# The q and k norms of four tiles at once, and half of the S5 output tables in the input jobs

**Profile.** The page is one execution under the profiler, slowest core; times in us unless marked ns, Lnnn a source line. Parts: engine busy times, 40 slices in busy tenths (PEclk is TensorE's granted clock), DMA queues, the critical chain, the costliest instruction groups (busy, mean ns, idle before and its releaser), DMA issues.

```text
span 914.8 us, 17309 instructions; the slowest of 8 cores (905.4 to 914.8 us)
## 1 busy us (share of the span) xinstructions
PE 866.1 (95%) x7168; PEld 717.5 (78%) x7168; DVE 572.4 (63%) x1028; ACT 331.6 (36%) x556; POOL 207.3 (23%) x365
## 2 busy tenths in 40 slices
PE   4899999978899998999999999999999999899998
PEld 3367877745587777788888888888888899889998
DVE  2869879889535786777777755777773213344420
ACT  4355543466753424444442113444442211120000
POOL 2840048888620123111110000111112220000000
PEclk9799999999998997999999999999999999999999
DMA  9834313256425554465565653555552664999940
GB/s 276 293 88 143 116 47 115 59 149 155 101 94 143 162 202 161 139 207 207 207 224 188 233 206 103 207 184 190 182 171 79 239 202 166 306 302 320 320 166 21
DMA packets 44670, 161.76 MB, mean 177 GB/s; under 512 B 6160, under 2 KB 10672, under 8 KB 38192
## 3 DMA queue, kind: packets, MB, share of 16 engines
q1 hardware_dynamic: 44400, 160.05, 53.8%
q10 hardware_dynamic: 192, 0.61, 0.2%
HBM read 158.11 MB, written 0.43 MB: 173 GB/s over the span
## 4 chain that ended last, share of the span: by engine, by line
PE 66%; DVE 3%; DMA 2%; issue 1%; ACT 1%; SPq 0%; ACTq 0%; DVEq 0%
PE pj L1421 41%; PE pj L1408 7%; PE pb L1408 4%; PE pa L1408 4%; PE pj L1725 2%; DMA ada_w<-in_ada_w 2%; PE pj L1439 1%; PE pj L1814 1%; PE pb L1446 1%; DVE w_lo L982 1%; DVE ada_acc L993 1%; PE pn L1822 1%; PE pj L1729 1%; PE pj L1822 1%; PE pj L1650 0%
## 5 line engine op out<-in xcount | busy, mean ns | idle before, releaser
L677 ACT ACTIVATE w_hi<-w_raw 128x1024 fp32r<-128x1024 f32 (+2 forms) x88 | 96.5, 1098 | 263.2 <-PE pj L1421 251.5
L1421 PE MATMUL pj<-h_hi,w_hi 128*128 128x512 f32 x448 | 179.4, 401 | 1.2 <-ACT gpad L919 1.2
L1421 PE MATMUL pj<-h_hi,w_lo 128*128 128x512 f32 x448 | 174.9, 390 | 0.0
L1421 PE MATMUL pj<-h_lo,w_hi 128*128 128x512 f32 x448 | 174.6, 390 | 0.0
L982 DVE TENSOR_TENSOR w_lo<-w_raw,w_hi 128x1024 fp32r<-128x1024 f32 (+2 forms) x88 | 112.6, 1281 | 77.8 <-ACT w_hi L677 77.3
L993 DVE SCALAR_TENSOR_TENSOR ada_acc<-ada_w,cond,ada_acc 128x256 f32<-128x256 f32 x216 | 111.1, 580 | 0.0
L1421 PEld LDWEIGHTS pj<-h_hi,w_hi 128*128 128x128 f32 x448 | 84.2, 188 | 20.9 <-issue 2.8
L1421 PEld LDWEIGHTS pj<-h_hi,w_lo 128*128 128x128 f32 x448 | 84.1, 188 | 18.2
L1421 PEld LDWEIGHTS pj<-h_lo,w_hi 128*128 128x128 f32 x448 | 84.3, 188 | 17.9 <-issue 1.2
L651 POOL TENSOR_TENSOR hid_lo<-hidf,hid_hi 128x512 fp32r<-128x512 f32 x22 | 29.0, 1320 | 284.4 <-ACT hid_hi L924 284.4
L1421 PE MATMUL pj<-hid_hi,w_hi 128*128 128x512 f32 x176 | 70.2, 399 | 0.0
(11 more groups left out here) (322 smaller groups left out, 1542.1 us busy)
## 6 DMA issues: line engine op xcount, KB each, us to landing
ada_w<-in_ada_w SPq DMA_DIRECT2D x40, 1024.0 KB, 6.3
w_raw<-in_ffn_w_gate SPq DMA_DIRECT2D x24, 512.0 KB, 3.6
w_raw<-in_ffn_w_up SPq DMA_DIRECT2D x24, 512.0 KB, 4.2
w_raw<-in_ffn_w_down SPq DMA_DIRECT2D x16, 704.0 KB, 4.4
ring<-in_ffn_w_gate SPq DMA_DIRECT2D x17, 512.0 KB, 7.8
ring<-in_ffn_w_up SPq DMA_DIRECT2D x17, 512.0 KB, 8.4
ada<-in_ada_w SPq DMA_DIRECT2D x8, 1024.0 KB, 25.4
w_raw<-in_ab_w_in SPq DMA_DIRECT2D x16, 512.0 KB, 4.7
```

Source lines behind the costliest of these rows:

```text
L677: nc.scalar.activation(w_hi[u][:, 0:k, :], w_raw[u][:, 0:k, :], ACT.Copy).then_inc(w_hi_ready, 1)
L1421: ins = mm(acc[u], w[u][:, j, :], x(j), start=(i == 0 and p == 0), stop=(i == k - 1 and p == 2))
```

**Old kernel.**

| | before |
|---|---|
| median of 3 runs | 916.73 us |
| the profiled execution | 916.62 us, span 914.8 us |
| PE busy / DVE busy | 866.1 us (95%) / 572.4 us (63%) |
| DVE reciprocals of the norms (L1193) | x8, mean 3344 ns, 128.6 to 172.5 us |
| DVE multiplications of the norms (L1194) | x8, mean 802 ns |
| ACT square roots of the norms (L796) | x8, 121.3 to 169.1 us |
| one step of the output tables (L974, in the input jobs) | mean 773 ns |
| one input job on PE | 24 matmuls, one each 0.227 us |

**Reference program.**

```python
z = h @ w_in
u, q, k, v = jnp.split(z, [D_A, D_A + D_B, D_A + 2 * D_B], axis=-1)
y_a = _s5_mixer(u, ...)
q = _rms_norm(q.reshape(Bsz, T, N_HEADS_B, HEAD_DIM), q_g)
k = _rms_norm(k.reshape(Bsz, T, N_HEADS_B, HEAD_DIM), k_g)
v = v.reshape(Bsz, T, N_HEADS_B, HEAD_DIM)
y_b = _dilated_mixture_attention(q, k, v).reshape(Bsz, T, D_B)
return jnp.concatenate([y_a, y_b], axis=-1) @ w_out

def _rms_norm(x, g):
    xf = x.astype(jnp.float32)
    y = xf * lax.rsqrt(jnp.mean(xf * xf, axis=-1, keepdims=True) + EPS)
    return (y * g.astype(jnp.float32)).astype(x.dtype)
```

**Modification.** The squares of four tiles are kept. TensorE sums each tile's squares per head into 32 rows of one bank (16 rows for each head, since the weights are columns 48 to 79 of the matrix `head`), ScalarE takes one square root and VectorE one reciprocal for four tiles, and TensorE spreads them again to four banks, with weights that are one on a single row of each head and zero elsewhere. VectorE multiplies from those banks. The groups of four are formed at jobs 8 and 12 and spread at jobs 10 and 14. 24 steps of the output tables are now in the input jobs (jobs 5 to 14) and 24 in the attention, one per tile. `states(0)` comes after tile 30 instead of 28.

```diff
-        quarter = sb("quarter", [P, 1])
+        quarter = sb("quarter", [P, 2])
...
-        qsq = [at(f"qsq{i}", 88 + 2 * i, [P, TOK]) for i in range(2)]
-        qsd = [at(f"qsd{i}", 60 + 2 * i, [P, TOK]) for i in range(2)]
+        qsq = [at(f"qsq{i}", kb, [P, TOK]) for i, kb in enumerate((88, 90, 62, 58))]
+        qsd = at("qsd", 60, [P, TOK])
...
+        head_bank = [bank[1], bank[3], half[0], half[1]]
...
-        CP_AT = (0, 0, 0, 0, 0, 0, 6) + (12,) * 8 + (14, 18)
-        CP_BEFORE = 18
+        CP_AT = (0, 0, 0, 0, 0, 0, 4, 8, 10, 12, 13, 17, 18, 22, 22, 24, 24)
+        CP_BEFORE = 24
 
         def cp_first(n):
 
-            return min(CP_BEFORE + 5 * n // 4, 48)
+            return min(CP_BEFORE + n, 48)
...
-                if 5 <= n < 13:
-                    k = n - 5
-                    a.wait_ge(evac[k % 2], (k + 4) // 2 + 1)
-                    wait_pos(a, q_mm, k - 1)
-                    nc.scalar.activation(qsq[k % 2][:, :], z0[:, k, :], ACT.Square).then_inc(q_sq, 1)
-                if 6 <= n < 14:
-                    k = n - 6
-                    a.wait_ge(q_mm, k + 1)
-                    wait_pos(a, q_n, k - 1)
-                    nc.scalar.activation(qsd[k % 2][:, :], bank[1 + 2 * (k % 2)], ACT.Sqrt, bias=eps[:, 0:1], scale=1.0 / HD).then_inc(q_sd, 1)
+                if 4 <= n < 12:
+                    k = n - 4
+                    a.wait_ge(evac[u], n // 2 + 1)
+                    a.wait_ge(ut_tr, min(k + 3, 4))
+                    wait_pos(a, u_tr, min(k + 2, 4) if k >= 2 else 0)
+                    wait_pos(a, q_mm, k // 4)
+                    nc.scalar.activation(qsq[k % 4][:, :], z0[:, k, :], ACT.Square).then_inc(q_sq, 1)
+                if n in (8, 12):
+                    i = n // 4 - 2
+                    a.wait_ge(q_mm, i + 1)
+                    wait_pos(a, q_sp, i)
+                    nc.scalar.activation(qsd[:, :], bank[1], ACT.Sqrt, bias=eps[:, 0:1], scale=1.0 / HD).then_inc(q_sd, 1)
...
-                if n == TILES - 4:
+                if n == TILES - 2:
...
-            link(nc.vector.tensor_reduce(quarter[:, :], ident[:, ::32], mybir.AxisListType.X, ALU.add))
+            for h in range(2):
+                link(nc.vector.tensor_reduce(quarter[:, h:h + 1], ident[:, 16 * h::32], mybir.AxisListType.X, ALU.add))
...
+                if q == 1 and step == 0:
+                    v.wait_ge(ada_row_mm, ADA_IN)
...
-                if 7 <= n < 15:
-
-                    k = n - 7
-                    g = vecB[:, QG + k // 4:QG + 1 + k // 4]
-                    v.wait_ge(q_sd, k + 1)
-                    link(nc.vector.reciprocal(qsd[k % 2][:, :], qsd[k % 2][:, :]))
-                    nc.vector.scalar_tensor_tensor(z0[:, k, :], z0[:, k, :], g, qsd[k % 2][:, :], ALU.mult, ALU.mult).then_inc(q_n, 1)
+                if n in (9, 13):
+                    i = n // 4 - 2
+                    v.wait_ge(q_sd, i + 1)
+                    nc.vector.reciprocal(qsd[:, :], qsd[:, :]).then_inc(q_rc, 1)
+                if n in (11, 15):
+                    i = n // 4 - 2
+                    g = vecB[:, QG + i:QG + 1 + i]
+                    v.wait_ge(q_sp, i + 1)
+                    for j in range(4):
+                        nc.vector.scalar_tensor_tensor(z0[:, 4 * i + j, :], z0[:, 4 * i + j, :], g, head_bank[j], ALU.mult, ALU.mult).then_inc(q_n, 1)
...
+            def head_sums(i):
+
+                pe.wait_ge(q_sq, 4 * i + 4)
+                pe.wait_ge(rt_ev, 16)
+                wait_pos(pe, q_n, 4 * i)
+                for j in range(4):
+                    ins = mm(bank[1][32 * j:32 * j + 32, :], head[:, HD - 16:HD + 16], qsq[j][:, :], start=True, stop=True)
+                ins.then_inc(q_mm, 1)
+
+            def head_spread(i):
+
+                pe.wait_ge(q_rc, i + 1)
+                pe.wait_ge(r_ev, PAIRS)
+                wait_pos(pe, q_n, 4 * i)
+                for j in range(4):
+                    rows = slice(32 * j, 32 * j + 32)
+                    for h in range(2):
+                        ins = mm(head_bank[j][HD * h:HD * h + HD, :], quarter[rows, h:h + 1].broadcast_to([32, HD]), qsd[rows, :], start=True, stop=True)
+                ins.then_inc(q_sp, 1)
...
-                if 6 <= n < 14:
-
-                    k = n - 6
-                    pe.wait_ge(q_sq, k + 1)
-                    pe.wait_ge(rt_ev, 16)
-                    wait_pos(pe, q_sd, k - 1)
-                    mm(bank[1 + 2 * (k % 2)], head, qsq[k % 2][:, :], start=True, stop=True).then_inc(q_mm, 1)
+                if n in (8, 12):
+                    head_sums(n // 4 - 2)
+                if n in (10, 14):
+                    head_spread(n // 4 - 2)
```

More of the change, by code:

```diff
@@ L282, in build @@
         ut_tr = sem("ut_tr"); ut_ev = sem("ut_ev")
-        q_sq = sem("q_sq"); q_mm = sem("q_mm"); q_sd = sem("q_sd"); q_n = sem("q_n")
+        q_sq = sem("q_sq"); q_mm = sem("q_mm"); q_sd = sem("q_sd"); q_n = sem("q_n"); q_rc = sem("q_rc"); q_sp = sem("q_sp")
         v_tr = sem("v_tr"); v_k = sem("v_k")
@@ L286, in build @@
         a_k = sem("a_k"); a_o = sem("a_o"); a_sp = sem("a_sp"); a_rc = sem("a_rc"); yb_f = sem("yb_f"); yb_hi = sem("yb_hi"); yb_lo = sem("yb_lo")
-        u_tr = sem("u_tr"); u_ev = sem("u_ev"); rs_f = sem("rs_f"); rs_b = sem("rs_b"); rt_tr = sem("rt_tr"); rt_ev = sem("rt_ev")
+        u_tr = sem("u_tr"); u_ev = sem("u_ev"); rs_done = sem("rs_done"); rt_tr = sem("rt_tr"); rt_ev = sem("rt_ev")
         sp_zero = sem("sp_zero"); r_mm = sem("r_mm"); r_ev = sem("r_ev"); x_zero = sem("x_zero"); sc_mul = sem("sc_mul"); sc_add = sem("sc_add")
-        cp_f = sem("cp_f"); cp_b = sem("cp_b"); bbd_ready = sem("bbd_ready"); k_mm = sem("k_mm"); k_ev = sem("k_ev"); sp_ready = sem("sp_ready"); sp_i_ready = sem("sp_i_ready")
+        cp_done = sem("cp_done"); bbd_ready = sem("bbd_ready"); k_mm = sem("k_mm"); k_ev = sem("k_ev"); sp_ready = sem("sp_ready"); sp_i_ready = sem("sp_i_ready")
         o_mm = sem("o_mm"); o_ev = sem("o_ev"); y_tr = sem("y_tr"); y_ev = sem("y_ev"); ya_h = sem("ya_h"); ya_l = sem("ya_l")
@@ L1106, in inputs @@
                     tt(t2, pi, br, ALU.mult)
-                    nc.vector.tensor_tensor(rs[q % 2][d][1][:, :, :, :], t1, t2, ALU.add).then_inc((rs_f, rs_b)[d], 1)
-                    v.wait_ge((rs_f, rs_b)[d], q + 1)
+                    nc.vector.tensor_tensor(rs[q % 2][d][1][:, :, :, :], t1, t2, ALU.add).then_inc(rs_done, 1)
+                    v.wait_ge(rs_done, 2 * q + d + 1)
             for j in range(0, KD, 2):
@@ L1172, in output_step @@
                 else:
-                    nc.vector.tensor_tensor(cp[q][d][1][:, :, :, :], t1, t2, ALU.subtract).then_inc((cp_f, cp_b)[d], 1)
-                    v.wait_ge((cp_f, cp_b)[d], q + 1)
+                    nc.vector.tensor_tensor(cp[q][d][1][:, :, :, :], t1, t2, ALU.subtract).then_inc(cp_done, 1)
+                    v.wait_ge(cp_done, 2 * q + d + 1)
             v.wait_ge(s5g, 2)
@@ L1578, in input_tables @@
             def input_tables(q, part):
-                pe.wait_ge((rs_f, rs_b)[part], q + 1)
+                pe.wait_ge(rs_done, 2 * q + part + 1)
                 for b in range(2 * part, 2 * part + 2):
@@ L1665, in response @@
             def response(q):
-                pe.wait_ge(cp_f, q + 1)
-                pe.wait_ge(cp_b, q + 1)
+                pe.wait_ge(cp_done, 2 * q + 2)
                 pe.wait_ge(bbd_ready, 4 * q + 4)
```

**After the run.** Run time went down by 0.94%.

The changed kernel took 908.15 us (median of nine runs) against 916.14 us for the kernel before (ten runs beside it): ratio 0.9906, 95% interval 0.9887 to 0.9925, about 8.6 us less. The profiled execution took 907.45 us, its slowest core 905.7 us. In some executions of each kernel some cores run slower at a lower granted clock: the ratios leave these executions out (hence 8.6 us, and not the 8.0 us between the medians), and of the kernel with the old table schedule, whose profile is of such an execution, only the stretches up to the start of outputs(0) are used.

What follows compares the result with a forecast made beforehand. TensorE was taken to bound the input jobs and to share the attention's bound with VectorE. Savings of 3.6, 4 and 3 us, together 10.6 us, less at most 1 us for the scan, gave 907 us (902 to 913).

Steps and rivals of the forecast that it cites:

- the three terms: The forecast's savings: 3.6 us of TensorE work in the input jobs, 4 us in the attention, 3 us at its end.
- The reciprocals are worth nothing by themselves, but make the room: Input jobs: the 20 us of VectorE reciprocals removed save no time themselves but make room for six more table steps.
- TensorE in the jobs: Input jobs: eight head sums go (8.2 us), two groups' sums and spreads cost 4.6 us: 3.6 us less.
- the doubtful step: Input jobs: a group's eight spreads, on four row strips and two column halves, overlap and take some 1.1 to 1.2 us.
- a slower kernel of 926 us: Input jobs: if spread strips did not overlap, jobs grow by 16.3 us, time 926 us; over 2% slower, chance 0.02.
- Six table steps at 0.77 us in the attention: Attention: six output table steps leave while VectorE sets its pace, at 0.77 us or a little more each: 4 us less.
- The end of the attention: Before outputs(0): later states(0) no longer holds back the last exponential, where TensorE idled 2.82 us; 3 us less.
- The scan takes back 1 us at most: Start of outputs(0): the GpSimd scan, its copies and states(0) allow no start before about 243 us, costing at most 1 us.

**Why the prediction was right, and which of its terms were off.**

The forecast was 907 us (902 to 913); measured were 908.15 us, ratio 0.9906. By the trace outputs(0), the first step of TensorE that needs both the end of the attention and the serial scan on GpSimd, starts 9.1 us earlier. Three causes make this up, each measured with its own kernel: the later place of states(0), four copies on ScalarE (3.8 us of the 9.1, the largest; moved alone in the kernel before it gave ratio 0.9957), the six steps of the output tables that left the attention (2.4 us; with them back the attention took 62.4 instead of 59.9 us), and fewer TensorE matmuls for the norms in the input jobs (2.2 us; with the norms of four tiles alone the ratio was 0.9981). The first and the third stand alone; the second needs the new norms, which make its room. The rest, some 0.7 us, is mostly a shorter attention beside these norms, which may be no effect of theirs (see the end of this section).

The total owes something to luck: two of the three terms were too high, by 1.4 and 1.6 us, and one too low, by 0.8 us, so that 10.6 us less at most 1 us came close to the 9.1 us at outputs(0) and the 8.6 us at the end.

**The reciprocals are worth nothing by themselves, but make the room.** Right, and the most useful part. Six reciprocals of 3.35 us that compute nothing, put back into the jobs of a kernel with the old table schedule, changed the stretch of the jobs by less than 0.1 us. But with the old norms under the new schedule the jobs took 90.1 us instead of 80.5 us, and the kernel was no faster than before (ratio 1.0016, 0.9983 to 1.0048): VectorE was busy 9.8 of every 10 us, and TensorE waited 5.6 us for the low parts of the weights, which VectorE makes. So in the jobs the norms are worth 2.2 us alone, and 9.6 us as soon as the moved steps are there.

**TensorE in the jobs: 3.6 us forecast, 2.2 us measured.** The mechanism was right and the saved term mis-sized. Each head sum (the matmul that sums the squares of a tile's heads) was priced by its duration in the rows, 1.02 us, but in the timeline a matmul begins before the one ahead of it has ended. In the kernel before, a job with a sum took 6.34 us from one sum to the next:

```profile
141.41 1.02 PE L1616 MATMUL pj<-qsq,pack 128*128 128x512 f32 x2
...
147.75 1.02 PE L1616 MATMUL pj<-qsq,pack 128*128 128x512 f32 x2
```

The 24 matmuls of a job start 0.227 us apart, 5.4 us in all, also from one job to the next where nothing stands between (46 distances from 133.01 to 143.43 us in the changed kernel). A sum thus cost 0.9 us, for the five that stood between two jobs without other work. In the changed kernel two jobs and a group took 12.11 us with sums (144.79 to 156.90 us) and 12.15 us with spreads (156.90 to 169.05 us), so that a group cost 1.2 to 1.3 us, where 1.1 to 1.2 were forecast. Eight sums at 0.9 us less four groups at 1.2 to 1.3 us are the 2.2 us that were measured. That eight matmuls of 32 rows by 64 columns lie side by side was the doubtful step, on which a slower kernel of 926 us would have followed; the timeline shows 1.04 us from the first of the eight to the next job. The Trainium skill, "TensorEngine Tiling (Array Packing)", Key Properties, says that different tiles of the array can load and multiply in parallel; the trace agrees with that, with 1.04 us for the eight.

**Six table steps at 0.77 us in the attention: 4 us forecast, 2.4 us measured.** The failed step is that VectorE sets the pace of all of the attention. It was busy 17.3 of 20 us in the kernel before, not 20; a step less saves 0.4 us, about half of its own time. (The whole time agrees: with the old table schedule, and six idle reciprocals that cost nothing, the ratio was 0.9939 instead of 0.9906, about 3 us.) With the norms as well, TensorE's idle time in the attention fell by 3.0 us, from 9.3 to 6.3 us, at the same 53.7 us of work, and the attention by as much; in its last 20 us TensorE was busy 19.16 us after the change and 18.17 before. Our reading, which no run isolates, is that the loop through TensorE, VectorE and ScalarE takes turns as the limit.

**The end of the attention: 3 us forecast, 3.8 us measured.** The idle time of 2.8 us behind the early states(0) was counted, not what comes after it, and the two parts were each mis-sized. After that wait TensorE's granted clock was 0.57 to 0.58 over the next 4 us, that is mostly 1.2 GHz, and the denominators took 1.88 to 1.98 us instead of 1.09; with states(0) late the clock stays at 1.00 there on all cores. With the early states(0) some cores of two kernels kept the full clock after the same wait of 2.8 us: there the end of the attention took 10.71 us, against 12.1 to 12.9 us on cores whose clock fell and 8.82 us with states(0) late. So the wait itself is worth 1.9 us, and the other 1.9 us of the 3.8 are the clock. The Trainium skill, "TensorE: Matmul & The Clock Gate", What's actually happening, names the same two states, 1.2 GHz idle and 2.4 GHz busy; the traces of the kernel before and of the changed one agree, with a granted clock of either 0.5 or 1.00 at any time.

**The scan takes back 1 us at most.** It took back nothing, and the forecast had it too close: outputs(0) did come at 243 us, but behind states(0), not behind the scan. The copies that follow the scan began at 234.4 us in the mean, 4.4 us earlier than before, where 2 us were forecast. And the scan wasn't the limit in the kernel before either: with its last step still at 237.7 us, late states(0) alone brought the end of the attention to 8.83 us.

Open: why the norms also shorten the attention by 0.4 to 0.6 us; in one kernel the cores differ by up to 1.4 us in this stretch (62.4 to 63.8 us before), so it may be no effect at all. Open too is the last part of the kernel, after the transposes that end layer 0: the means of the spans less those of that mark lie between 173.8 and 175.4 us in the profiles that can be compared, 173.8 before and 175.3 changed, so that 9.7 us at the mark are 8.3 us at the end.

**What to carry to other kernels.**

Work taken off an engine that isn't the limit is worth what you put in its place: sum that engine's busy time in the stage first. From 130 to 180 us VectorE was busy 45.3 of 50 us in the kernel before and TensorE all 50; with the six table steps moved in and the old norms VectorE was busy 49.2 us, and set the pace. Price a matmul that joins a dense row by the distance between starts with and without it, not by its duration. In an in-order queue look for work that isn't needed yet ahead of work that another engine waits for: moving four copies behind one exponential gave the largest single part here, with no work saved at all. A stall of TensorE can cost more than its length: here about as much again, by the clock that fell after it.

**What the runs showed of the hardware that was not expected.**

The serial scan on GpSimd got shorter although nothing in it changed: from its first to its last step 109.7 us before, 105.4 us with norms of four and the old table schedule, 107.2 us with the new one, where the old norms gave 110.8 us. In the kernel before VectorE multiplied by the reciprocals in SBUF, and the scan's operations beside it took longer; in the changed kernel the factors lie in PSUM and they don't. Timeline before, core 6:

```profile
159.14 0.46 POOL L621 TENSOR_TENSOR scan<-xs,step 128x128 f32<-128x128 f32 x1
...
160.35 0.75 DVE L1194 SCALAR_TENSOR_TENSOR z<-z,pack,qsd 128x512 f32<-128x512 f32 x1
...
160.48 0.94 POOL L621 TENSOR_TENSOR scan<-xs,step 128x128 f32<-128x128 f32 x1
...
161.71 1.23 DVE L982 TENSOR_TENSOR w_lo<-w_raw,w_hi 128x1024 fp32r<-128x1024 f32 x1 [0.61 <-ACT w_hi L677]
...
161.89 1.23 POOL L626 TENSOR_TENSOR xs<-xs,scan 128x64 f32<-128x64 f32 x1
```

And the changed kernel, core 1:

```profile
149.89 1.41 DVE L1203 SCALAR_TENSOR_TENSOR z<-z,pack,pj 128x512 f32<-128x512 f32 x2
...
150.12 0.46 POOL L622 TENSOR_TENSOR scan<-xs,step 128x128 f32<-128x128 f32 x1
...
150.66 0.32 POOL L625 TENSOR_TENSOR xs<-xs,scan 128x64 f32<-128x64 f32 x1
...
151.05 0.32 POOL L627 TENSOR_TENSOR xs<-xs,scan 128x64 f32<-128x64 f32 x1
```

A scan operation of 0.46 us took 0.94 us beside a VectorE multiplication with two inputs in SBUF, and one of 0.32 us took 1.23 us beside the subtraction of two SBUF tiles; beside the multiplication with one input in PSUM they keep their 0.46 and 0.32 us. In the kernel before, the scan's operations that met one of the eight old multiplications took 3.3 us more in sum than undisturbed ones; that this is most of the 4.3 us saved is likely, but no run isolates it. The Trainium skill, "SBUF — State Buffer", SBUF: two separate sides, says that a VectorE operation with two SBUF inputs and a GpSimd operation that reads SBUF exclude each other on a shared pair of ports; the trace agrees. Beside a reciprocal, with one input, the scan's operations keep 0.46 and 0.32 us; six more reciprocals in the jobs still lengthened the scan by 0.9 us (105.4 to 106.3 us), which stays unexplained.
